# Own-row, value, state and outer products of a hybrid decoder layer in plain fp32 instead of three fp32r passes

### What does this kernel compute?

```python
h = rmsnorm(x, norm_mix) * (1.0 + sc_mix) + sh_mix
proj = h @ w_in                                  # queries, keys, values, gates, merge gates
# GLA and mLSTM: state after all earlier rows = sum of decay * k_t v_t^T, then the own rows
state = state * dl[..., None] + jnp.einsum('bhsk,bhsv->bhkv', ke, vv)
# gated DeltaNet: a recurrence of its own (not touched here)
y = gates[:, :, 0] * y_gla + gates[:, :, 1] * y_ml + gates[:, :, 2] * y_gdn
x = x + gt_mix * (y @ w_out)
h = rmsnorm(x, norm_ffn) * (1.0 + sc_ffn) + sh_ffn
x = x + gt_ffn * ((silu(h @ w_gate) * (h @ w_val)) @ w_down)
return rmsnorm(x, norm_final)
```

### What does the change do?

In the first section only the four key units and their rows are still split. Query, gate and value units are multiplied straight from the raw slot with `own_t`, a raw copy of the own tile's transpose; outer products read `h_rows` and an unsplit `kw`, and G and the state products are fp32. Raw slots are 4, then 7; one split slot is left. In the tail the output projection and the FFN's gate and value units are fp32 from nine raw slots; only the down units are split. The tail's norms are taken in parts, and the end works in halves.

```diff
-    RAW = [sb(f"raw{i}", [P, KT, UW]) for i in range(2)]
-    W = [[sb(f"w{i}_{h}", [P, KT, UW], F32R) for h in ("hi", "lo")] for i in range(2)]
+    RAW_EARLY, RAW_ALL = 4, 7
+    RAW = [sb(f"raw{i}", [P, KT, UW]) for i in range(RAW_EARLY)]
+    W = [sb(f"w_{h}", [P, KT, UW], F32R) for h in ("hi", "lo")]
...
+    def own_product(bank, u):
+        for k in range(KT):
+            mm = nc.tensor.matmul(bank, own_t[:, k], RAW[raw_slot[u]][:, k], start=(k == 0), stop=(k == KT - 1))
+        return mm
...
     def own_unit_pe(pe, u, n):
-        weights_ready(pe, u)
+        raw_arrived(pe, u)
         bank_free(pe, n)
-        mixed(banks[n % 2][:, 0:UW], u, OWN).then_inc(sem(f"ub_up{n % 2}"), 1)
+        own_product(banks[n % 2][:, 0:UW], u).then_inc(sem(f"ub_up{n % 2}"), 1)
...
         elif op == "outer":
-            pe.wait_ge(sem("kw_lo"), m + 1)
-            pe.wait_ge(sem("ht_lo"), m + 1)
+            bank_done(pe, key_use[m])
...
             for d in range(KT):
-                for n, (wp, hp) in enumerate(PASSES):
-
-                    last = mm(banks[4 + d // 2][:, d % 2 * UW:d % 2 * UW + UW], ht[m % 2][hp][:, d * P:d * P + P],
-                              kw[m % 2][wp][:], start=(s == 0 and d % 2 == 0 and n == 0),
-                              stop=(s == PAST - 1 and n == 2), skip_group_check=True)
+                last = mm(banks[4 + d // 2][:, d % 2 * UW:d % 2 * UW + UW],
+                          h_rows[:, OWN - 1 - s, d * P:d * P + P], kw[:, m % 2],
+                          start=(s == 0 and d % 2 == 0), stop=(s == PAST - 1), skip_group_check=True)
...
             for k in range(KT):
-                for j, (wp, hp) in enumerate(PASSES):
-                    last = mm(banks[2][:, 0:UW], G[hp][:, k, head], W[w_slot[u]][wp][:, k], start=(k == 0 and j == 0),
-                              stop=(k == KT - 1 and j == 2))
+                last = mm(banks[2][:, 0:UW], G[:, k, head], RAW[raw_slot[u]][:, k], start=(k == 0), stop=(k == KT - 1))
...
-    def t_mixed(pe, a, src):
+    def t_product(pe, a):
         u, n = a["u"], a["use"]
-        t_ready(pe, u)
+        t_arrived(pe, u)
         if n >= 2:
             pe.wait_ge(sem(f"tb_read{n % 2}"), n // 2)
         for k in range(KT):
-            for p, (wp, hp) in enumerate(PASSES):
-                last = nc.tensor.matmul(banks[n % 2][:, 0:UW], src[hp][:, k], tw[u % T_W][wp][:, k],
-                                        start=(k == 0 and p == 0), stop=(k == KT - 1 and p == 2))
+            if k % 4 == 0 and a["j"] == 0 and "wait" in a:
+                pe.wait_ge(sem(f"turned{k // 4}"), a["wait"])
+            last = nc.tensor.matmul(banks[n % 2][:, 0:UW], aT[:, k], t_raw_of(u)[:, k], start=(k == 0),
+                                    stop=(k == KT - 1))
...
-    def rms(act, step, src, name):
-        step(A(t_sq[:], src[:], ACT.Square, accum_out=rs_t[:, 0:1]))
+    def rms(act, step, parts, name):
+        step(A(rs_t[:, 8:8 + parts.shape[1]], parts, ACT.Copy, accum_out=rs_t[:, 0:1]))
...
         elif op == "final":
-            dve.wait_ge(sem("down_up"), J)
             for half in range(2):
+                dve.wait_ge(sem("down_up"), 2 * J - 1 + half)
...
-            step(stt(x1[:], x1[:], rs_t[:, 2:3], gains[:, 1], ALU.mult, ALU.mult), "y_out")
+            for half in range(2):
+                cols = slice(half * 512, half * 512 + 512)
+                step(stt(x1[:, cols], x1[:, cols], rs_t[:, 2:3], gains[:, 1, cols], ALU.mult, ALU.mult), "y_out")
```

More of the change, by code:

```diff
@@ L262, in keys_and_values @@
                 queries = [unit_op("query", 0, j) for j in range(2)]
-                add(queries[0][0][0], **queries[0][0][1])
+                add(queries[0][0], **queries[0][1])
                 add("split", u=k_unit)
-                add(queries[0][1][0], **queries[0][1][1])
-                for op, a in queries[1]:
-                    add(op, **a)
+                add(queries[1][0], **queries[1][1])
             for s in range(NT):
@@ L281, in keys_and_values @@
             for f in (2 * g, 2 * g + 1):
[L282 to L287, removed]
+                if f == 2 * g and (kind, g) != (1, 1):
+                    add("split", u=(n + "_k", UW) if g == 0 else ("ml_k", 0))
                 add("value", kind=kind, f=f, u=(n + "_v", f * UW), grp=2 * kind + g)
@@ L294, in unit_op @@
         which = {"g" if op == "query" else "j": j}
-        return ("split", dict(u=(name, col))), (op, dict(kind=kind, u=(name, col), **which))
+        return op, dict(kind=kind, u=(name, col), **which)
     def head(part, kind, f):
@@ L307, in spread @@
         for n, unit in enumerate(units):
-            split, product = unit_op(*unit)
-            put(kind, g, first + every * n, split)
-            put(kind, g, first + every * (n + 1), product)
+            put(kind, g, first + every * (n + 1), unit_op(*unit))
     def heads(kind):
@@ L339, in _build @@
     between = [[ml[2][2], ml[3][0]], [ml[2][3], ml[3][1]], [ml[3][2]], [ml[3][3]]]
-    AHEAD_Z = 3
-    tail = [split for split, _ in zm[:AHEAD_Z]] + [ml[2][1]]
+    tail = [ml[2][1]]
     for n in range(2 * GLA_H):
-        tail += [zm[n][1]] + [split for split, _ in zm[n + AHEAD_Z:n + AHEAD_Z + 1]]
+        tail.append(zm[n])
         tail += between[n] if n < len(between) else []
@@ L349, in _build @@
     for op, a in plan:
-        if op == "split":
+        if "u" in a and a["u"] not in unit_no:
             unit_no[a["u"]] = len(unit_src)
@@ L362, in _build @@
             a["q_use"], a["k_use"] = (use_of[o, a["kind"], a["f"] // 2] for o in ("query", "key"))
-    last_at, split_at = {}, {}
+    first_at, split_units = {}, []
     for n, (op, a) in enumerate(plan):
+        if "u" in a:
+            first_at.setdefault(a["u"], n)
         if op == "split":
[L367 to L370, removed]
+            a["n"] = len(split_units)
+            split_units.append(a["u"])
+    raw_slot, raw_before = {}, {}
     for u in range(len(unit_src)):
[L373 to L379, removed]
+        slots = RAW_ALL if u >= 3 and first_at[u - 3] > past_done else RAW_EARLY
+        last_in = {c: max([v for v in raw_slot if raw_slot[v] == c], default=None) for c in range(slots)}
+        c = min(last_in, key=lambda c: -1 if last_in[c] is None else last_in[c])
+        raw_slot[u], raw_before[u] = c, last_in[c]
+    key_use = [a["use"] for op, a in plan if op == "key" and a["s"] < PAST]
     unit_end = {}
@@ L457, in pe_part @@
             m = grp * PAST + s
-            pe.wait_ge(sem("kw_lo"), m + 1)
-            pe.wait_ge(sem("ht_lo"), m + 1)
+            bank_done(pe, key_use[m])
             if s == 0 and grp:
-                pe.wait_ge(sem("G_lo"), 4 * grp)
+                pe.wait_ge(sem("G_act"), 2 * grp)
+                pe.wait_ge(sem("G_dve"), 2 * grp)
             if s == 0 and grp == 1:
@@ L475, in pe_part @@
             vi = 4 * a["kind"] + f
[L476 to L479, removed]
+            own_unit_pe(pe, u, n)
+            pe.wait_ge(sem("G_act"), 2 * (grp + 1))
+            pe.wait_ge(sem("G_dve"), 2 * (grp + 1))
             if vi:
@@ L561, in act_part @@
                 step(A(zt[:], zt[:], ACT.Ln, bias=1.0), "z_ln")
[L562 to L572, removed]
             if kind == 0:
@@ L682, in dve_part @@
             bank_ready(dve, n)
-            if m:
-                dve.wait_ge(sem("kw_hi"), m)
+            if m >= 2:
+                dve.wait_ge(sem("outer_up"), m - 1)
             if kind == 0:
-                step.free(tt(kw_f[:], bank, g_e[:], ALU.mult), n)
+                step.free(tt(kw[:, m % 2], bank, g_e[:], ALU.mult), n)
             else:
@@ L689, in dve_part @@
                 w = w_ml[:, tile, 2 * g:2 * g + 2].unsqueeze(2).broadcast_to([P, 2, P])
-                step.free(tt(kw_f[:].rearrange("p (h d) -> p h d", h=2), bank.rearrange("p (h d) -> p h d", h=2), w,
-                             ALU.mult), n)
+                step.free(tt(kw[:, m % 2].rearrange("p (h d) -> p h d", h=2),
+                             bank.rearrange("p (h d) -> p h d", h=2), w, ALU.mult), n)
                 if s == 0:
@@ L694, in dve_part @@
                         dve.wait_ge(sem("state_up"), 4 + 2 * g)
-                    step(dve.tensor_copy(k_acc[:], kw_f[:]), "k_acc")
+                    step(dve.tensor_copy(k_acc[:], kw[:, m % 2]), "k_acc")
                 else:
-                    step(tt(k_acc[:], k_acc[:], kw_f[:], ALU.add), "k_acc")
-            dve.wait_ge(sem("kw_hi"), m + 1)
-            step(tt(kw[m % 2][1][:], kw_f[:], kw[m % 2][0][:].bitcast(F32), ALU.subtract), "kw_lo")
+                    step(tt(k_acc[:], k_acc[:], kw[:, m % 2], ALU.add), "k_acc")
         elif op == "outer_out":
[L701 to L704, removed]
-                        G[0][:, two].rearrange("p k n -> p (k n)").bitcast(F32), ALU.subtract), "G_lo")
+            dve.wait_ge(sem("outer_up"), PAST * (a["grp"] + 1))
+            if a["grp"]:
+                dve.wait_ge(sem("state_up"), 2 * a["grp"])
```

(150 more changed lines are left out.)

151 lines of the change are left out of this document (72 added, 79 removed).

### Where does the old version spend its time?

One profiled execution on the slowest core, in us unless ns is written; L12 is line 12 of the kernel. 1 busy time (PEld: TensorE's weight loads), 2 busy tenths in 40 slices (PEclk: granted clock), 3 DMA queues, 4 the chain that ended last, 5 costly groups with the idle time before them and its releaser, 6 DMA issues. The chain is left out here.

```text
span 1228.1 us, 17847 instructions; the slowest of 8 cores (1215.1 to 1228.1 us)
## 1 busy us (share of the span) xinstructions
PE 1025.9 (84%) x6689; PEld 893.3 (73%) x6689; DVE 690.6 (56%) x955; ACT 561.0 (46%) x907; POOL 478.1 (39%) x436
## 2 busy tenths in 40 slices
PE   6869898888998987749879996999798869669995
PEld 2357797778898987647768885888687757358884
DVE  0482534544785674744736654675657544285774
ACT  2253435434454434424646353746446421235663
POOL 1022424334443643532344314524242330148995
PEclk9868788889999999779989697989889855589998
DMA  9832113123124333524323222222221129396990
GB/s 268 235 84 69 48 36 103 57 69 114 58 70 138 104 103 104 171 72 126 84 72 90 74 73 70 62 79 58 82 53 40 33 59 274 95 282 185 300 299 22
DMA packets 138297, 135.52 MB, mean 110 GB/s; under 512 B 27218, under 2 KB 119890, under 8 KB 137955
## 3 DMA queue, kind: packets, MB, share of 16 engines
q1 hardware_dynamic: 137700, 133.34, 37.6%
q0 software_dynamic: 512, 1.05, 0.4%
HBM read 130.70 MB, written 3.67 MB: 109 GB/s over the span
## 5 line engine op out<-in xcount | busy, mean ns | idle before, releaser
L791 POOL TENSOR_TENSOR w_lo<-raw,w_hi 128x1024 fp32r<-128x1024 f32 x40 | 122.8, 3069 | 238.6 <-ACT w_hi L548 238.4
L401 PE MATMUL bank<-w_hi,hT_hi 128*128 128x256 f32 x544 | 168.4, 310 | 24.5 <-POOL w_lo L791 13.9
L401 PE MATMUL bank<-w_hi,hT_lo 128*128 128x256 f32 x544 | 162.4, 299 | 0.0
L401 PE MATMUL bank<-w_lo,hT_hi 128*128 128x256 f32 x544 | 162.0, 298 | 0.0
L2038 POOL TENSOR_TENSOR tw_lo<-t_raw,tw_hi 128x1024 fp32r<-128x1024 f32 x37 | 117.7, 3182 | 93.4 <-ACT tw_hi L1954 91.0
L1340 PE MATMUL bank<-hT_hi,dw_hi 128*128 128x512 f32 (+1 forms) x320 | 132.0, 413 | 15.3 <-POOL dw_lo L1665 14.3
L401 PEld LDWEIGHTS bank<-w_hi,hT_hi 128*128 128x128 f32 x544 | 114.2, 210 | 33.9 <-issue 16.3
L1340 PE MATMUL bank<-hT_hi,dw_lo 128*128 128x512 f32 (+1 forms) x320 | 122.9, 384 | 0.0
L1340 PE MATMUL bank<-hT_lo,dw_hi 128*128 128x512 f32 (+1 forms) x320 | 122.7, 384 | 0.0
L1665 POOL TENSOR_TENSOR dw_lo<-dw_raw,dw_hi 128x1024 fp32r<-128x1024 f32 x24 | 60.3, 2510 | 154.1 <-ACT dw_hi L1449 153.8
L401 PEld LDWEIGHTS bank<-w_hi,hT_lo 128*128 128x128 f32 x544 | 114.4, 210 | 0.2
(11 more groups left out here) (363 smaller groups left out, 2485.2 us busy)
## 6 DMA issues: line engine op xcount, KB each, us to landing
raw<-w_in SPq DMA_DIRECT2D x40, 1024.0 KB, 5.3
t_raw<-w_ffn_up SPq DMA_DIRECT2D x22, 1024.0 KB, 12.1
mod_raw<-ada_w SPq DMA_DIRECT2D x64, 256.0 KB, 3.1
dw_raw<-w_in SPq DMA_DIRECT2D x24, 512.0 KB, 4.3
t_raw<-w_ffn_down SPq DMA_DIRECT2D x11, 1024.0 KB, 12.4
ada_raw<-ada_w SPq DMA_DIRECT2D x8, 1024.0 KB, 18.5
t_raw<-w_out SPq DMA_DIRECT2D x4, 1024.0 KB, 13.0
h_rows<-x SPq DMA_DIRECT2D x7, 512.0 KB, 15.3
```

Source lines behind the costliest of these rows:

```text
L401: mm = nc.tensor.matmul(bank, hT[hp][:, k, tile * P:tile * P + P], w[wp][:, k, cols], start=(k == 0 and n == 0), stop=(k == KT - 1 and n = ...
L791: step(pool.tensor_tensor(w[1][:, 0:4], raw[:, 0:4], w[0][:, 0:4].bitcast(F32), ALU.subtract), "w_lo_pool")
```

### What were the times without the change?

| what | value |
|---|---|
| time, median of 3 runs | 1251.82 us (1231.61 to 1270.46) |
| the profiled execution: its time, and the span of its slowest core | 1229.85 us, 1228.1 us |
| busy over the span: PE, DVE, ACT, POOL | 1025.9, 690.6, 561.0, 478.1 us |
| 84 to 200 us: PE busy, granted clock | 105.59 of 116.00 us, 0.79 |
| 200 to 300 us | 84.14 of 100.00 us, 0.90 |
| 300 to 400 us | 90.60 of 100.00 us, 0.97 |
| 400 to 500 us | 83.79 of 100.00 us, 0.93 |
| 500 to 560 us | 37.03 of 60.00 us, 0.77 |
| 1068 to 1113 us (tail, output projection) | 33.42 of 45.00 us, 0.75, 224 GB/s |
| chain of waits, largest share | POOL tw_lo L2038, 8% of the span |
| L791 POOL w_lo, 40 units | 122.8 us, 3069 ns each |
| L548 ACT w_hi, 40 units | 76.6 us, 1914 ns each |
| L795 POOL ht_lo, 28 tiles | 69.6 us, 2487 ns each |

### What happened to the run time?

New time over old: 0.942, so faster.

The changed kernel is faster: 0.942 of the time before, with a 95% interval of 0.934 to 0.951. Undisturbed runs took 1163.5 and 1162.2 us, against 1231.6 and 1236.7 us before; in its two other runs (1181.4 and 1222.6 us) two or four cores of one half of the chip were granted a lower clock, as happens to either kernel, and ratios and comparisons go by undisturbed runs. The profiled execution took 1163.5 us, its slowest core 1161.7 us. The prediction was 1264 us.

A forecast was written before the change was run, and what follows sets the result against it. TensorE was taken to set the first section's pace: fp32 adds about 46 us, fewer waits and a shorter prologue save 30, the tail stays, so +16 us. Forecast 1264 us, range 1225 to 1292 us.

The forecast's parts named there:

- What fp32 costs: First section: 576 products go from three fp32r passes to fp32, 40 us more at full clock, about 46 at mean clock.
- What the splits cost: First section: waits for w_lo and G_lo, 18 us, nearly go, perhaps half of la's 19; with small waits, prologue: 30 us.
- strongest way to the other side: First section: clock from 0.87 to near 1, products 45 us sooner, kernel about 1222 us; chance of over 2% faster: 0.25.
- The tail: FFN turns from GpSimd-bound to TensorE-bound, 5 to 10 us longer; output projection and end in halves give it back; tail unchanged.

### Why was the prediction wrong?

It said 16 us slower, 1264 us; the kernel became about 6% faster. Its starting point, 1264 less 16 or 1248 us, was also above the 1229.85 us of the profiled run, which gives 18 of the 100 us by which it missed. The sum had three terms.

**What fp32 costs: right.** The prediction read an fp32 product of 256 columns at 0.43 us against 0.36 us for three fp32r passes, and put 40 us at full clock, 46 us at the mean clock, on the first section. With the splits gone in both, the fp32 form made that section 36.7 us longer (387.1 to 423.8 us) and TensorE 40 us busier. Where the splits stayed, it cost 24 us: TensorE was busy 36 us longer and idle 11 us less, so part of the extra work fell into time in which it waited anyway.

**What the splits cost: the step that failed.** The prediction said that splits "run beside it and mostly cost only what TensorE waits for them", counted 18 us of waits for w_lo and G_lo, half of the 19 us for la, and small ones, and put 30 us. With products in fp32 both times, taking the splits out shortened the first section by 75.0 us (498.8 to 423.8; 70.0 us with both measured on one chip); with three fp32r passes both times, by 87.5 us (474.6 to 387.1). This is the main cause of the measured outcome: less the 37 us that fp32 costs there, it makes the section 51 us shorter, of 67 us in the profiled spans. The tail gave 10 us. The second section, whose code is the same, gave 7 us; it gave as much where the splits stayed and the products were fp32 (529.6 to 522.9 us), so the splits are not its cause, and what is stays open.

Two parts were missed. The larger is idle time of another name. TensorE was idle 75 us in the section and is idle 14 now, though only some 22 us of the waits named a lo tile that the change removes. The prediction's first figures, 401 us busy of the 476 from 84 to 560 us, held 75 us of idle time too; it priced only the waits with such a name, and half of one other. When TensorE waited for hi tiles in place of lo tiles, in a kernel with fp32 products and all its splits, the section got only 6.5 us shorter and its wait for la stayed at 21.4 us; with the splits gone that wait is 0.6 us. The splits delay tiles that they do not make. The kernel before shows how on its slowest core: the timeline of VectorE, ScalarE, GpSimd and TensorE around one such wait (in brackets the idle time before an instruction and what ended it).

```profile
122.44 1.23 DVE L659 TENSOR_TENSOR w_lo<-raw,w_hi 128x1024 fp32r<-128x1024 f32 x1 [1.16 <-ACT w_hi L548]
123.70 0.50 DVE L1038 COPY pg<-bank 128x328 f32<-128x328 f32 x1
124.23 1.73 DVE L1040 TENSOR_TENSOR capped<-pg,gb 128x64 f32<-128x64 f32 x1
126.00 2.38 DVE L1041 TENSOR_TENSOR raw_g<-pg,gb 128x64 f32<-128x64 f32 x1
128.41 0.20 DVE L1042 TENSOR_SCALAR raw_g<-pg 128x64 f32<-128x64 f32 x1
128.64 0.42 DVE L673 SCALAR_TENSOR_TENSOR la<-bank,zt 128x256 f32<-128x256 f32 x1
...
123.23 0.42 ACT L561 ACTIVATE zt<-zt 128x256 f32<-128x256 f32 x1
...
122.48 3.40 POOL L791 TENSOR_TENSOR w_lo<-raw,w_hi 128x1024 fp32r<-128x1024 f32 x1 [6.14 <-ACT w_hi L548]
125.96 2.34 POOL L795 TENSOR_TENSOR ht_lo<-h_rows,ht_hi 128x1024 fp32r<-128x1024 f32 x1
...
129.12 1.22 PE L451 MATMUL bank<-la,after 128*128 128x256 f32 x2 [4.50 <-DVE la L673]
```

la is ready to be made at about 123.7 us, when ScalarE ends zt. VectorE has just ended its own half of a split then, and has a copy and two small operations of 64 columns before la; the two take 1.73 and 2.38 us. They end at 125.96 and 128.38 us, where GpSimd's splits end at 125.88 and 128.30: VectorE's operations last as long as GpSimd's split does. la comes at 129.06 us, and TensorE has stood for 4.50 us. In the changed kernel, where no GpSimd split runs beside them, the same two operations stand before la too, and take 0.23 us each:

```profile
115.47 0.23 DVE L1010 TENSOR_TENSOR capped<-pg,gb 128x64 f32<-128x64 f32 x1
115.73 0.23 DVE L1011 TENSOR_TENSOR raw_g<-pg,gb 128x64 f32<-128x64 f32 x1
```

So 3.65 us of this wait are in the two operations alone. The Trainium skill, SBUF — State Buffer, section SBUF: two separate sides, says that VectorE and GpSimd share a port pair as an exclusive lock: of a VectorE operation with two SBUF inputs (or in one of its two-port modes) and a GpSimd operation that reads SBUF, the one that starts first keeps the other waiting. The trace agrees, in these lines and in the following ones: la itself, with a PSUM input, takes 424 ns in every kernel, la_acc, with two SBUF inputs, takes 1172 ns beside the splits and 426 without them. The copy of la in SBUF is held up as well.

Instructions of la on core 0 (min, median and max in ns), splits kept in fp32 and then the changed kernel:

```profile
L675 DVE SCALAR_TENSOR_TENSOR la<-bank,zt x14: 423/424/425, 103.1 to 276.9; 128x256 f32<-128x256 f32 x14
L682 DVE TENSOR_TENSOR la_acc<-la_acc,la x10: 425/1172/2212, 113.6 to 270.6; 128x256 f32<-128x256 f32 x10
L680 DVE COPY la_acc<-la x2: 1162/1344/1527, 105.2 to 205.8; 128x256 f32<-128x256 f32 x2
```

```profile
L650 DVE SCALAR_TENSOR_TENSOR la<-bank,zt x14: 424/425/426, 97.6 to 240.0; 128x256 f32<-128x256 f32 x14
L657 DVE TENSOR_TENSOR la_acc<-la_acc,la x10: 424/426/427, 104.3 to 234.6; 128x256 f32<-128x256 f32 x10
L655 DVE COPY la_acc<-la x2: 293/294/295, 99.7 to 186.4; 128x256 f32<-128x256 f32 x2
```

How much of the 50 us of idle time is this lock, and how much is work that merely stands in line behind a split on VectorE and ScalarE, no run separates.

The second part is the clock. After the wait of 4.50 us above, the fp32r products start 0.21 us apart, which is 1.2 GHz for 256 columns; from 134.8 us they start 0.13 us apart again, as they did before the wait.

```profile
131.42 0.42 PE L469 MATMUL bank<-kw_lo,ht_hi 128*128 128x256 f32 x1
131.64 0.41 PE L469 MATMUL bank<-kw_hi,ht_hi 128*128 128x256 f32 x1
...
134.95 0.31 PE L469 MATMUL bank<-kw_hi,ht_lo 128*128 128x256 f32 x1
135.08 0.30 PE L469 MATMUL bank<-kw_lo,ht_hi 128*128 128x256 f32 x1
```

The same core by stretches of 10 us:

```profile
220.00:230.00 10.00, 4.69 (x24) 4.11 (x23) 7.61 (x6) 2.98 (x6) 4.78 (x2) 0.68 0.24 69
...
240.00:250.00 10.00, 10.00 (x78) 9.43 (x77) 4.22 (x7) 5.38 (x8) 5.83 (x2) 1.00 0.30 91
...
490.00:500.00 10.00, 5.74 (x31) 5.54 (x32) 9.09 (x6) 5.43 (x6) 8.85 (x3) 0.67 0.54 154
```

In the stretches in which TensorE was busy 4.69 and 5.74 us, the granted clock was 0.68 and 0.67, between its levels of 2.4 and 1.2 GHz; from 240 to 250 us, busy throughout, it had 1.00. A wait is paid twice, as idle time and as slow matmuls after it: with the same matmuls in fp32, busy time fell by 25 us as the idle time fell by 50 (core 0, splits kept against splits gone). The prediction had this as its strongest way to the other side, about 1222 us, but gave a result over 2% faster a chance of 0.25, and left out the idle time that goes with it. It read its mean clock of near 0.87 on the slowest core, whose first section had 0.88; the median of the eight cores was 0.92. By the Trainium skill, TensorE: Matmul & The Clock Gate, section What's actually happening, the array is throttled by default and its own activity releases the clock; the trace agrees.

**The tail: nearly right.** It was to stay as it was, with an FFN 5 to 10 us longer now that TensorE bounds it, and the rest giving that back. The bound moved as said: a gate or value unit takes 3.45 us of TensorE. But the FFN, from its first gate product to the end of its last product, took 112.5 us before and 112.3 after on the slowest cores. The "about 105 us" of before was the mis-sized number: 33 units pass GpSimd at 3.34 us a unit, 110 us, as the prediction's own 29 units in 97 us would have given. The output projection with the second norm, 36.4 to 30.0 us, and the end in halves, 10.5 to 7.5 us, gave the 10 us.

### What carries over to other kernels?

Helper work on other engines is not free just because the bottleneck engine seldom waits for its result by name: look at what stands behind it in those engines' order, and at how long their small operations last beside it. Here one may pay TensorE 20% more for a product (0.43 against 0.36 us) and come out 6% ahead of the whole kernel, as ScalarE, VectorE and GpSimd are freed. And once the idle time of a dense TensorE stage is known, count its loss of clock with it: half as much again in this kernel (25 us on 50).

### What did the runs show of the hardware that was not expected?

- A VectorE operation on 64 columns with two SBUF inputs took 2.38 us beside a GpSimd split of 2.34 us; a copy of 256 columns in SBUF took 1344 ns in place of 294. Without the splits the 64-column operation took 0.23 us.
- In the kernel before, cores 4 and 5 were granted 0.78 and 0.79 from 84 to 200 us, cores 6 and 7 0.97 and 0.94, and core 5 held 0.81 while it was busy throughout. Core 5, then core 6, from 140 to 190 us:

```profile
140.00:190.00 50.00, 49.40 (x338) 46.76 (x337) 21.98 (x43) 20.03 (x33) 15.79 (x7) 0.81 0.14 43
```

```profile
140.00:190.00 50.00, 47.04 (x363) 44.29 (x363) 22.12 (x42) 22.44 (x35) 18.85 (x7) 1.00 0.21 64
```

  The Trainium skill, TensorE: Matmul & The Clock Gate, section Seeing it yourself, tells of a peak-current limit that takes a whole die to 13/16 (0.81) in dense work. The number agrees; here it took two cores of a die and left core 6 at full clock. Dense fp32r work did not bring it on by itself: without splits and with three passes (on another chip, over one fixed slice of weights) the clock was 0.99 from 90 to 440 us on core 0, and the fp32 products of the changed kernel had 0.99 and 1.00 from 84 to 400 us.
